# Gated delta groups of a two-layer trunk: q and k normed and transposed ahead of v, their squares summed on ScalarE

## The edit

On VectorE the three remaining taps of q and k of the next group are finished before the outputs of this group are normed. The squares of q and k are summed by ScalarE as it squares them, with the rounding of the previous outputs between the two blocks; VectorE's reduction goes. VectorE norms q and k between v's second and third tap, ahead of the decay's subtraction. TensorE transposes the normed q and k into banks 4 and 5 before v's back-transposes, and the previous group's `outputs_T` goes behind the back-transposes of q and k. GpSimd scales q (`qdec`) before it forms `EB`. The first entry of each `FILLED` group goes from 8 to 9, and some others move.

```diff
@@ -398,10 +398,10 @@
             return again * NE + (NE - 1)
 
         STEPS = 4
-        FULL_GROUP = ((8, 12, 16, 20, 22, 25, 29, 32), ((34, 36), (38, 40), (42, 44), (46, 48), (50, 53), (56, 58)), (60, 61, 63, 64))
-        FILLED = (((8, 13, 16, 20, 23, 28, 29, 31), ((32, 33), (34, 36), (37, 39), (39, 41), (41, 43), (43, 44)), (45, 46, 47, 48)),
+        FULL_GROUP = ((9, 12, 14, 17, 20, 23, 27, 32), ((34, 36), (38, 40), (42, 44), (46, 48), (50, 53), (56, 58)), (60, 61, 63, 64))
+        FILLED = (((9, 13, 16, 20, 23, 28, 29, 31), ((32, 33), (34, 36), (37, 39), (39, 41), (41, 43), (43, 44)), (45, 46, 47, 48)),
                   FULL_GROUP, FULL_GROUP,
-                  ((8, 12, 16, 18, 20, 22, 23, 24), ((24, 24),) * 6, (24,) * 4))
+                  ((9, 12, 14, 17, 20, 21, 23, 24), ((24, 24),) * 6, (24,) * 4))
         QK_BLOCK0, OUT_BLOCK0 = (1, 2, 4, 7), ((3, 5), (6, 8), (9, 10))
         QK_PART_AT, OUTPUTS_AT = ((1, 2), (2, 3), (2, 3)), ((0, 0), (4, 5), (4, 5), (0, 0))
         AHEAD = ((4, 5, 6, 6, 6, 7, 7, 7, 8, 9), (4, 5, 6, 7, 7, 8, 8, 9, 10, 11), (4, 5, 6, 7, 7, 8, 8, 9, 10, 11),
@@ -626,13 +626,13 @@
 
             for g in range(GROUPS):
                 rsqrt(r8, ss8, 8, "qk_sums", g + 1, 1.0)
+                pool.wait_ge(sem("qkn_ready"), g + 1)
+                scaled(g, 0, qdec, egc, 1)
                 pool.wait_ge(sem("decay_ready"), g + 1)
                 for b in range(TB):
                     be = beta[:, b * VH + g * GH:b * VH + g * GH + GH].unsqueeze(2).broadcast_to([P, GH, P])
                     i = pool.tensor_tensor(EB[:, 4 * b:4 * b + 4, :], E[:, 4 * b:4 * b + 4, :], be, ALU.mult)
                 i.then_inc(sem("EB_ready"), 1)
-                pool.wait_ge(sem("qkn_ready"), g + 1)
-                scaled(g, 0, qdec, egc, 1)
                 pool.wait_ge(sem("EB_ready"), g + 1)
                 pool.tensor_tensor(E, E, tb_("tri").unsqueeze(1).broadcast_to([P, 8, P]), ALU.mult).then_inc(sem("masked"), 1)
                 pool.wait_ge(sem("A_ready"), g + 1)
@@ -880,30 +880,32 @@
                     if t % 4 == 0:
                         act.wait_ge(sem("ch_psum"), 2 * g + t // 4 + 1)
                     act.activation(cvall[:, t, :], conv_src(t), ACT.Copy, scale=tap(g, t, 3)).then_inc(sem("tap_ready"), 1)
-                if g:
-                    outputs_hi(g - 1)
-                else:
+                if g == 0:
                     hi_panels.upto(LIST[0] + 2)
                 act.wait_ge(sem("conv_ready"), 2 * g + 1)
                 act.activation(cvall[:, 0:4, :], cvall[:, 0:4, :], ACT.Silu).then_inc(sem("convs_ready"), 1)
-                ahead(0)
                 act.wait_ge(sem("back_psum"), 2 * g + 1)
                 for b in range(TB):
-                    i = act.activation(qkT[:, 4 * b:4 * b + 4, :], four(4 + b), ACT.Square)
-                i.then_inc(sem("qk_squares"), 1)
+                    for j in range(4):
+                        i = act.activation(qkT[:, 4 * b + j, :], bank[4 + b][:, j * P:(j + 1) * P], ACT.Square,
+                                           accum_out=ss8[:, 4 * b + j:4 * b + j + 1])
+                    if g and b == 0:
+                        outputs_hi(g - 1)
+                i.then_inc(sem("qk_sums"), 1)
                 for b in range(TB):
                     i = act.copy(qk[:, 4 * b:4 * b + 4, :], four(4 + b))
                 i.then_inc(sem("qk_ready"), 1)
+                ahead(0)
+                act.wait_ge(sem("qkT_psum"), g + 1)
+                for b in range(TB):
+                    i = act.copy(qkT[:, 4 * b:4 * b + 4, :], four(4 + b))
+                i.then_inc(sem("qkT_ready"), 1)
                 act.wait_ge(sem("conv_ready"), 2 * g + 2)
                 act.activation(cvall[:, 4:8, :], cvall[:, 4:8, :], ACT.Silu).then_inc(sem("convs_ready"), 1)
                 gate_silu(g)
                 act.wait_ge(sem("dec_ready"), g + 1)
                 act.activation(E, E, ACT.Exp).then_inc(sem("decay_ready"), 1)
                 ahead(1)
-                act.wait_ge(sem("qkT_psum"), g + 1)
-                for b in range(TB):
-                    i = act.copy(qkT[:, 4 * b:4 * b + 4, :], four(b))
-                i.then_inc(sem("qkT_ready"), 1)
 
                 act.wait_ge(sem("qdT_psum"), g + 1)
                 act.copy(qdecT, four(4)).then_inc(sem("qdT_ready"), 1)
@@ -1243,14 +1245,19 @@
                 def ahead(place):
                     lo_panels.upto(LIST[g] + AHEAD_LO[g][place] - 1)
 
-                conv_taps(g, 0, (1, 0) if g else (2, 1, 0))
+                if g == 0:
+                    conv_taps(g, 0)
+                    lo_panels.upto(LIST[0] + 2)
+                conv_taps(g, 1, (2,))
                 if g:
                     outputs_lo(g - 1)
-                else:
-                    lo_panels.upto(LIST[0] + 2)
-                conv_taps(g, 1)
-                dve.wait_ge(sem("qk_squares"), g + 1)
-                dve.tensor_reduce(ss8, qkT, AX_X, ALU.add).then_inc(sem("qk_sums"), 1)
+                conv_taps(g, 1, (1,))
+                dve.wait_ge(sem("qk_ready"), g + 1)
+                dve.wait_ge(sem("rs_ready"), 3 + 3 * g + 1)
+                r3 = r8.rearrange("p (b n) -> p b n", b=TB)
+                link(dve.tensor_scalar(r3[:, :, 0:2], r3[:, :, 0:2], BH ** -0.5, None, ALU.mult))
+                dve.tensor_tensor(qk, qk, r8.unsqueeze(2).broadcast_to([P, 8, P]), ALU.mult).then_inc(sem("qkn_ready"), 1)
+                conv_taps(g, 1, (0,))
                 dve.wait_ge(sem("R_psum"), g + 1)
                 for b in range(TB):
                     col = gc[:, b * VH + g * GH:b * VH + g * GH + GH].unsqueeze(2).broadcast_to([P, GH, P])
@@ -1258,12 +1265,6 @@
                 link(i)
                 i = dve.scalar_tensor_tensor(out=E, in0=E, scalar=-1.0, in1=E, op0=ALU.mult, op1=ALU.min)
                 i.then_inc(sem("dec_ready"), 1)
-
-                dve.wait_ge(sem("qk_ready"), g + 1)
-                dve.wait_ge(sem("rs_ready"), 3 + 3 * g + 1)
-                r3 = r8.rearrange("p (b n) -> p b n", b=TB)
-                link(dve.tensor_scalar(r3[:, :, 0:2], r3[:, :, 0:2], BH ** -0.5, None, ALU.mult))
-                dve.tensor_tensor(qk, qk, r8.unsqueeze(2).broadcast_to([P, 8, P]), ALU.mult).then_inc(sem("qkn_ready"), 1)
 
                 dve.wait_ge(sem("back_psum"), 2 * g + 2)
                 for b in range(TB):
@@ -1347,7 +1348,7 @@
                             projected_v(g + 1)
                         ahead(9)
                         if g + 1 < GROUPS:
-                            conv_taps(g + 1, 0, (2,))
+                            conv_taps(g + 1, 0)
 
                     dve.wait_ge(sem("rs_ready"), 3 + 3 * g + 2 + b)
                     o3 = otmp[b][:, :].rearrange("p (h d) -> p h d", h=GH)
@@ -1912,33 +1913,32 @@
                             i = pe.transpose(conv_src(t)[:, b * P:(b + 1) * P], src[:, b, t % 4 * P:(t % 4 + 1) * P], ident)
                     i.then_inc(sem("ch_psum"), 1)
                 filling(0)
-                if g:
-                    outputs_T(g - 1)
-                filling(1)
                 pe.wait_ge(sem("convs_ready"), 2 * g + 1)
                 for t in range(4):
                     for b in range(TB):
                         i = pe.transpose(bank[4 + b][:, t * P:(t + 1) * P], cvall[:, t, b * P:(b + 1) * P], ident)
                 i.then_inc(sem("back_psum"), 1)
-                filling(2)
+                if g:
+                    outputs_T(g - 1)
+                filling(1)
                 pe.wait_ge(sem("gm_ready"), g + 1)
                 if g:
                     pe.wait_ge(sem("onlo_ready"), 2 * g)
                 for b in range(TB):
                     i = pe.matmul(bank[b], tb_("ones"), gm[:, 4 * b:4 * b + 4, :], start=True, stop=True)
                 i.then_inc(sem("R_psum"), 1)
+                filling(2)
+                pe.wait_ge(sem("qkn_ready"), g + 1)
+                for b in range(TB):
+                    for t in range(4):
+                        i = pe.transpose(bank[4 + b][:, t * P:(t + 1) * P], qk[:, 4 * b + t, :], ident)
+                i.then_inc(sem("qkT_psum"), 1)
+                filling(3)
                 pe.wait_ge(sem("convs_ready"), 2 * g + 2)
                 for t in range(4):
                     for b in range(TB):
                         i = pe.transpose(bank[2 + b][:, t * P:(t + 1) * P], cvall[:, 4 + t, b * P:(b + 1) * P], ident)
                 i.then_inc(sem("back_psum"), 1)
-                filling(3)
-                pe.wait_ge(sem("qkn_ready"), g + 1)
-                pe.wait_ge(sem("dec_ready"), g + 1)
-                for b in range(TB):
-                    for t in range(4):
-                        i = pe.transpose(bank[b][:, t * P:(t + 1) * P], qk[:, 4 * b + t, :], ident)
-                i.then_inc(sem("qkT_psum"), 1)
                 filling(4)
                 pe.wait_ge(sem("qkT_ready"), g + 1)
                 pe.wait_ge(sem("vb_ready"), g + 1)
@@ -1955,6 +1955,7 @@
```

(1 more changed line is left out.)

## What the kernel has to compute

```python
def gated_deltanet(h, w_in, conv_w, a_log, dt_bias, norm_g, w_o):
    proj = h @ w_in
    qkv, z, b, a = jnp.split(proj, [...], axis=-1)
    qkv = jax.nn.silu(causal_depthwise_conv(qkv, conv_w))      # 4 taps
    q, k, v = jnp.split(qkv, [B_QK_DIM, 2 * B_QK_DIM], axis=-1)
    q = jnp.repeat(l2norm(q.reshape(...)) * (B_HEAD_DIM ** -0.5), rep, axis=2)
    k = jnp.repeat(l2norm(k.reshape(...)), rep, axis=2)
    beta = jax.nn.sigmoid(b)
    g = -jnp.exp(a_log) * jax.nn.softplus(a + dt_bias)
    o = chunk_gated_delta_rule(q, k, v, beta, g)
    o = o * lax.rsqrt(jnp.mean(o * o, axis=-1, keepdims=True) + RMS_EPS) * norm_g
    o = o * jax.nn.silu(z)
    return o @ w_o

# in chunk_gated_delta_rule
    gc = jnp.cumsum(g, axis=-1)
    decay = jnp.exp(jnp.where(causal, gc[..., :, None] - gc[..., None, :], -jnp.inf))
    a_low = jnp.where(strict, einsum(k_beta, k) * decay, 0.0)
    t_inv = lax.linalg.triangular_solve(eye + a_low, eye, ...)
```

## The kernel as it stood

| what | us |
|---|---|
| median of 3 runs (lowest, highest) | 1522.36 (1522.28, 1526.58) |
| the profiled execution's own time | 1524.39 |
| its span in the profile | 1522.6 |
| PE busy | 1491.7 |
| DVE busy | 543.9 |
| ACT busy | 370.3 |
| POOL busy | 158.2 |
| 325 to 400 us: PE, DVE, ACT, POOL busy | 72.33, 59.98, 42.58, 24.11 |
| 400 to 470 us: PE, DVE, ACT, POOL busy | 69.65, 50.27, 35.62, 25.03 |
| 470 to 541 us: PE, DVE, ACT, POOL busy | 70.28, 51.44, 37.81, 22.93 |
| 541 to 590 us: PE, DVE, ACT, POOL busy | 43.49, 35.33, 29.47, 17.82 |

### One profiled run, no edit

How to read it: one execution, slowest core, us unless ns; L and a number is a source line. 1 busy time by engine, 2 the same in 40 slices (tenths; PEclk the granted TensorE clock), 3 DMA queues, 4 the chain that set the end, 5 groups by cost and what they waited for, 6 DMA issues and landing times.

```text
span 1522.6 us, 34574 instructions
## 1 busy us (share of the span) xinstructions
PE 1491.7 (98%) x15454; PEld 878.5 (58%) x15454; DVE 543.9 (36%) x773; ACT 370.3 (24%) x594; POOL 158.2 (10%) x167
## 2 busy tenths in 40 slices
PE   8999999999999998999999999999999999999997
PEld 6778888877777777634344345344344344444444
DVE  5755455576958675512022021021011201210221
ACT  5554443474646454200000000000000000000000
POOL 0100000123424232001000000010010010010000
PEclk9999999999999999999999999999999999999999
DMA  9337555543242305699999999999999999999991
GB/s 347 110 99 266 193 171 189 189 143 113 82 144 79 111 28 185 232 373 416 420 417 420 410 418 420 402 419 421 408 420 419 402 419 420 408 421 415 411 421 52
DMA packets 113097, 450.37 MB, mean 296 GB/s; under 512 B 11136, under 2 KB 42400, under 8 KB 82240
## 3 DMA queue, kind: packets, MB, share of 16 engines
q1 hardware_dynamic: 109424, 437.10, 73.2%
q0 software_dynamic: 3536, 11.14, 1.9%
HBM read 440.87 MB, written 7.34 MB: 294 GB/s over the span
## 4 chain that ended last, share of the span: by engine, by line
PE 92%; DVE 4%; ACT 2%; issue 1%; DMA 1%; SPq 0%; POOL 0%; POOLq 0%; DVEq 0%; ACTq 0%
PE banks L2097 38%; PE banks L2112 19%; PE banks L1561 8%; PE banks L1563 8%; PE banks L1562 8%; PE banks L2001 1%; PE banks L1977 1%; PE banks L1629 1%; DMA raw<-in_attn_w_qkv_dram 1%; DVE cvall L1234 1%; DVE wlo L1033 1%; PE banks L2049 1%; PE banks L1990 1%; PE banks L2011 1%; PE banks L1684 1%
## 5 line engine op out<-in xcount | busy, mean ns | idle before, releaser
L2097 PE MATMUL banks<-ring,xg 128*32 128x512 f32 (+1 forms) x6144 | 581.1, 539 | 0.0
L2097 PEld LDWEIGHTS banks<-ring,xg 128*32 128x32 f32 x6144 | 198.8, 110 | 369.8 <-issue 367.1
L2112 PE MATMUL banks<-ring,ehT 128*32 128x256 f32 x5376 | 293.0, 379 | 0.0
L1384 DVE TENSOR_TENSOR ehid<-banks,esil 64x1536 f32<-64x1536 f32 (+1 forms) x32 | 81.0, 2530 | 564.9 <-ACT esil L958 564.4
L2112 PEld LDWEIGHTS banks<-ring,ehT 128*32 128x32 f32 x5376 | 174.6, 110 | 120.0 <-issue 7.4
L958 ACT ACTIVATE esil<-banks 64x1536 f32<-64x1536 f32 (+1 forms) x32 | 39.4, 1277 | 698.1 <-PE banks L2097 698.1
L1033 DVE TENSOR_TENSOR wlo<-raw,whi 128x2048 fp32r<-128x2048 f32 x74 | 173.0, 2338 | 78.5 <-ACT whi L708 78.4
L1561 PE MATMUL banks<-whi,xhi 128*128 128x512 f32 x448 | 182.9, 408 | 3.1 <-DVE xlo L1125 1.9
L1563 PE MATMUL banks<-whi,xlo 128*128 128x512 f32 x448 | 175.3, 391 | 0.0
L1562 PE MATMUL banks<-wlo,xhi 128*128 128x512 f32 x448 | 174.9, 390 | 0.0
L708 ACT CAST whi<-raw 128x2048 fp32r<-128x2048 f32 x74 | 141.2, 1907 | 48.9 <-PE banks L1563 44.5
(11 more groups left out here) (328 smaller groups left out, 1179.3 us busy)
## 6 DMA issues: line engine op xcount, KB each, us to landing
ring<-in_moe_w_down_dram SPq DMA_DIRECT2D x112, 1024.0 KB, 10.9
ring<-in_moe_w_up_dram SPq DMA_DIRECT2D x64, 1024.0 KB, 12.1
ring<-in_moe_w_gate_dram SPq DMA_DIRECT2D x64, 1024.0 KB, 11.1
ring<-in_moe_w_gate_dram SPq DMA_DIRECT2D x64, 768.0 KB, 8.5
ring<-in_moe_w_up_dram SPq DMA_DIRECT2D x64, 768.0 KB, 9.9
raw<-in_dn_w_in_dram SPq DMA_DIRECT2D x16, 1024.0 KB, 5.1
raw<-in_ffn_w_gate_dram SPq DMA_DIRECT2D x22, 512.0 KB, 4.0
raw<-in_ffn_w_up_dram SPq DMA_DIRECT2D x22, 512.0 KB, 4.9
```

What stands on the lines that cost most here:

```text
L1384: i = dve.tensor_tensor(ehid[64 * s:64 * s + 64, 0:TILES * n_].rearrange("p (t k j) -> p t k j", t=TILES, k=k_), by_row(products, s), by_r ...
L2097: p_ = pe.matmul(bank[3 * s + t][TILE * q:TILE * (q + 1), 0:n_], xg[:, t, k, :], w[q // 2][:, s, q % 2, :], start=k == 0, stop=k == KT - 1)
L2112: i = pe.matmul(token_tile(6, t, q, 256), ehT[c][:, h_:h_ + TILE], w[:, at_:at_ + 256], start=c == 0 and m == 0 and k == 0 and t % 2 == 0, ...
```

## A guess before measuring

TensorE was taken as the delta stage's limit, its matmul order fixed, so only its waits count. The terms +2.7, +1.4 and 0 sum to +4.1, carried through the expert stage: 1526.5 us, range 1522.8 to 1530.

## Measured

The edit cost 1.3% of the run time.

The changed kernel takes 1543.27 us (median of 4 runs, 1541.89 to 1543.36) where the kernel before takes 1523.11: a ratio of 1.0127 (95% interval 1.0115 to 1.0138). It is slower, and by 20 us instead of the 4 forecast. The profiled execution took 1543.19 us, its span is 1541.4 (before 1522.6), the expert stage's first matmul starts at 657.8 us instead of 639.0, and nothing behind that differs: the whole loss lies in the delta groups.

A forecast was written before the change was run, and what follows sets the result against it.

The forecast's parts named there:

- First group: Delta stage, before q's and k's transposes: nine filling steps instead of 13, about 2.7 us new idle time, lost: +2.7.
- Second and third group: Delta stage, TensorE's order: four waits of a few tenths in the new order, +0.7 each group, +1.4 together.
- The fourth: Second and third group: one of four estimated waits of a few tenths; v's SiLU comes after the turned copies.
- Last group: 1.7 us wait shortens to about 0.5, exponential 2.7 us later, A starts no earlier; gain given back: 0.
- The estimate of EB: Last group: EB ends at about 566.5 instead of 563.8, behind an exponential estimated 2.7 us later.
- The clock, a term put at nothing: Delta stage, TensorE: the forecast names no clock term and takes a filling step at 0.68 us.

## Looking back

### Why the prediction was wrong

The direction was right (slower, though a time within 0.3% was given the larger chance, 0.53 against 0.42), the size was not: 4 us were forecast and 20 measured. The main cause of the measured outcome is a wait that the prediction did not look for. The change puts the transposes of the normed q and k ahead of v's part in TensorE's list, in the later three groups also ahead of steps 15 and 16 of the filling, which complete z (the gate of the outputs), and in ScalarE's list z's SiLU stays behind v's SiLU. The 17th step of a group's filling writes the two banks that z's SiLU reads. Before, z's SiLU ended 17.2 us into the second group and that step came after it; now it ends 20.8 us into the group and TensorE stands still for it, 3.3 us in the first group and 1.9 us in each of the other three. With z's SiLU moved ahead of the copies of the transposed q and k, and steps 15 and 16 ahead of their transposes, the kernel took 1532.85 us instead of 1543.27: 10.4 of the 20 us. In the profiled executions it is 11.7 us, 4.4 of idle time and 7.3 of slow matmuls.

Step by step:

- *First group: four steps fewer ahead of the transposes of q and k, 2.7 us of idle time.* The wait was 3.04 us instead of 0.33, so the term itself was exact. What failed is that it stood alone: the group grew by 8.8 us, of which 3.3 is the wait for z's SiLU and 3.0 slower matmuls. Nor was the cure in those steps: with 13 steps put back the kernel took 1541.78 us, since TensorE then waited 2.1 us for the normed q and k. In that run the chain from the transposes of q and k over squares, power and norming took 7.0 us, less than the 8.8 us before the change, but only three steps of filling and the decay's matmuls were left to lay beside it, where before it had seven steps, the decay's matmuls and v's transposes.
- *Second and third group: four waits of a few tenths, 0.7 us each.* Three of them came (0.46 for SiLU, 0.24 for the previous outputs' remainder, 0.28 for the normed q and k in the second group). The fourth was to be a few tenths at v's SiLU and was 1.94 us at z's, one place earlier in TensorE's list. The second group also has a wait of 0.73 us at the start of its inverse that it did not have before. These groups grew by 3.2 and 3.8 us. This is the step that failed: it followed the steps of filling as if they waited for nothing, when each carries the waits of the bank that it writes.
- *Last group: the exponential later, EB at the same time, A no earlier: 0.* The estimate of EB held: it ends 25.2 us into the group (579.39 + 2.04 less 556.19), where 25.5 was estimated. The 1.7 us wait for the normed q and k went down to 0.28. But A does not start with EB's end: as before, it waits for TensorE's products of k and q, and these come late behind z's SiLU (1.94 us) and a slow stretch, so it starts 28.2 us into the group instead of 25.5. The group lost 3.6 us, and 3.0 of them came back with z's SiLU and steps 15 and 16 early.
- *The clock, a term put at nothing.* The prediction counted matmuls at one speed. In the changed kernel they took 8.1 us more in the four groups for the same work, with a granted clock of 0.93 to 1.00 in place of 0.97 to 1.00.

The last group in the changed kernel:

```profile
577.04 0.47 PE L1562 MATMUL banks<-whi,onhi 128*128 128x512 f32 x1 [1.94 <-issue]
577.91 1.91 PE L1940 MATMUL banks<-tabs,cvall 128*128 128x128 f32 x8
...
579.39 2.04 POOL L634 TENSOR_TENSOR EB<-E,par 128x512 f32<-128x512 f32 x2 [5.70 <-ACT E L907]
...
584.39 1.29 DVE L1289 TENSOR_TENSOR A<-banks,EB 128x512 f32<-128x512 f32 x2 [1.11 <-PE banks L1948]
```

What stays open: with z's SiLU and steps 15 and 16 early the kernel is still 9 us slower than before. Its trace has 7.1 us of that: the first group is 3.8 us longer (idle 6.6 us against 2.8; its wait for SiLU is 3.05), the second and third 1.7 and 1.6, the last 0.7, less the 0.7 us by which the first starts earlier. These come from waits that are read in the trace (SiLU, the outputs' remainder, z's SiLU still 0.5, and 0.8 at v times beta that the experiment itself made); no run took them away one by one, and with four more steps ahead of the first group's transposes as well the kernel still took 1530.87 us, as the wait only moved to the normed q and k. Nor does a run part the SiLU's place on ScalarE from the place of steps 15 and 16.

### What to carry to other kernels

When small operations are reordered between steps of independent filling, list for each step of filling the bank or buffer that it overwrites and who reads that last; the filling that is truly free ends at the first such step (here the 17th), and every chain that the new order puts ahead of that reader has to fit beside the free steps. Where the free steps themselves form what the reader reads, as they form z here, a step moved back delays the reader too. A wait called "issue" in the list of waits can be an ordinary semaphore: look in the timeline for what ended just before it. And adding filling where a wait is seen helps only if no later wait in the same list ends at a time that other engines set.

### What the runs showed of the hardware

The lower clock cost 8.1 us beside 11.3 us of waits. Stretches of 4 us of the changed kernel, columns as above:

```profile
328.00:332.00 4.00, 3.36 (x12) 0.57 0.00 0
...
340.00:344.00 4.00, 2.01 (x5) 0.77 0.02 4
...
496.00:500.00 4.00, 4.00 (x17) 0.60 0.00 0
...
592.00:596.00 4.00, 4.00 (x42) 0.50 0.90 322
```

0.50 is the lower of its two levels, 1.2 GHz, and 1.00 the upper, 2.4 GHz. At the lower one a step of filling takes 1.3 us (341.99 to 343.30) against 0.68, and eight transposes 1.97 us against 1.09. The drops at 328, 340 and 496 us stand behind single waits of 1.9 to 3.3 us. That at 592 us stands behind three shorter ones, 0.3, 1.4 and 0.4 us (at 587.52, 590.24 and 591.33), which the kernel before has as well (569.69 to 573.50) without a drop. Nor does every long wait bring one: after 1.94 us of idle time at 414.67 the clock stayed at 1.00, and after 3.04 us it fell in one kernel and after 3.05 us at the same place in another it did not. The Trainium skill, "TensorE: Matmul & The Clock Gate", section "What's actually happening", says that a gate passes all or half of the clock's pulses by how busy the engine has lately been, and that the number of slow matmuls at a kernel's start differs from run to run; the 0.50 agrees, and the two unlike outcomes are of that kind. So idle time like this came with several microseconds of slow matmuls in the changed kernel (8.1) and with few after z's SiLU and steps 15 and 16 were moved ahead (0.8): an estimate can put them at risk, but not say how many.

GpSimd's scaling of q took 3.08 to 3.09 us in the first three groups of the kernel before, beside VectorE's 2.93 us subtraction from SBUF to SBUF. It took 1.04 us in that kernel's last group, where no such subtraction ran, and in all groups of the changed kernel, beside VectorE's taps. In the changed kernel's second group EB fell beside such a subtraction instead and took 4.09 us, against 2.04 in the other three, and A waited 0.34 us for it. Such spans on GpSimd are rough, and no run here prices the collision.
